# Selecting 256 cached keys per sequence: a bitwise search with counts on 128 rows in place of 32 rounds of eight maxima on 8 rows

## What was changed

The scores are made transposed and spread: row 8p+b holds the 128 keys of page p of sequence b, so 129 elements on each of 128 rows in place of 2056 on 8. A search fixes the 256th largest score bit by bit: in each of 32 rounds DVE counts per row how many scores reach a trial value, PE sums the 16 rows of a sequence by one matmul of one column and hands the totals back, and DVE sets or drops a bit. The rounds stand inside `scan(0)`, one ahead of each of its first 32 steps; on PE one half block of the input projection stands between two totals, so blocks 26 to 41 lie there (before: 26 to 37). Then `pick` settles ties, ranks the chosen keys, spreads them back to sequences with six matmuls and makes the gather's row numbers, beside blocks 42 and 43. Blocks 44 to 47 stand among the norms (before: 38 to 41), and 48 to 53 (before: 42 to 53) ahead of the prompt's attention, beside `scan(1)`. All 32 rounds of eight maxima are gone from the DVE program.

Cut to its core:

```diff
@@ PE: after block 25
     s5_in(0)
-    w_in_blocks(26, 12)
+    def counting(i, s):
+        seq = 26 + s
+        pe.wait_ge(bank_free[seq % 4], seq // 4 + 1 + i)
+        for c in range(2):
+            slot = (2 * seq + c) % 4
+            pe.wait_ge(w_in[slot], ((2 * seq + c) // 4 + 1) * 16 + i * 32)
+            for k in range(8):
+                m = mm(main[seq % 4][:, 0:T], ring[:, slot, k * P:(k + 1) * P], xn[:, 8 * c + k, :],
+                       start=c == 0 and k == 0, stop=c == 1 and k == 7)
+            m.then_inc(units, 1)
+            pe.wait_ge(count_ready, i * 8 + (2 * s + c + 1))
+            mm(side[0][:, 0:1], same_seq, n_over, start=True, stop=True).then_inc(total_ready, 1)
+    pe.wait_ge(bu_copied, 32)
+    with pe.Fori(0, 4) as i:
+        for s in range(4):
+            counting(i, s)
+    pe.wait_ge(ties_counted, 1)
+    mm(side[0][:, 1:2], same_seq, n_above, start=True, stop=True)
+    mm(side[0][:, 2:3], before_seq, n_equal, start=True, stop=True).then_inc(ties_placed, 1)
+    w_in_unit(42, 0)
+    pe.wait_ge(picked, 1)
+    mm(side[0][:, 3:4], before_seq, prefix[:, P:NK], start=True, stop=True)
+    mm(side[0][0:NS, 4:5], is_seq, above[:, P:NK], start=True, stop=True).then_inc(picks_placed, 1)
+    w_in_unit(42, 1)
+    pe.wait_ge(per_seq_ready, 1)
+    for h in range(2):
+        for g in range(3):
+            n = min(3, NS - 3 * g)
+            if h == 1:
+                pe.wait_ge(spread_used, g + 1)
+            mm(side[1 + g][:, 0:n * (NK + 1)], rank_of[:, h * P:(h + 1) * P],
+               per_seq[:, 3 * g:3 * g + n, :].rearrange("p b n -> p (b n)"), start=True, stop=True).then_inc(spread_ready, 1)
+        w_in_unit(43, h)
+    pe.wait_ge(spread_used, 6)
     for t in range(12):
-        if t == 0:
-            pe.wait_ge(bu_copied, 32)
         if t >= 4:
             pe.wait_ge(qstd_ready, t - 3)
         pe.wait_ge(qsq_ready, t + 1)
         mm(side[t % 4][:, 0:T], ones, sq[:, t % 2, :], start=True, stop=True).then_inc(qsum_ready, 1)
         if t % 3 == 2:
-            w_in_blocks(38 + t // 3, 1)
+            w_in_blocks(44 + t // 3, 1)
...
-    w_in_blocks(42, 12)
+    w_in_blocks(48, 6)
...
-    pe.wait_ge(sel_ready, 1)
-    for h in range(2):
-        m = nc.tensor.transpose(side[0][:, h * NS:(h + 1) * NS], sel[:, h * P:(h + 1) * P], ident[0:NS, 0:NS])
-    m.then_inc(selt_ready, 1)
-    pe.wait_ge(gix_ready, 1)
...
@@ DVE
+    def count_at(values, bound):
+        tsc(counted, values, bound, 0.0, ALU.is_ge, ALU.add, accum_out=n_over).then_inc(count_ready, 1)
+    def bisect(n):
+        dve.wait_ge(total_ready, n + 1)
+        total = side[0][:, 0:1]
+        if n == 0:
+            st.mark(tsc(sign, total, float(TOPK_S), 2.0, ALU.is_ge, ALU.mult))
+            st.link(tsc(target, total, float(TOPK_S), float(2 * TOPK_S - 1 - NPAGES * NK), ALU.is_ge, ALU.mult))
+            st.mark(tsc(sign, sign, -1.0, None, ALU.add))
+            st.mark(tsc(target, target, float(NPAGES * NK + 1 - TOPK_S), None, ALU.add))
+            st.link(v.memset(trial, 1 << 30))
+            st.link(tsc(signed, score, sign, None, ALU.mult))
+        else:
+            bit = 1 << (31 - n)
+            st.link(tsc(refused, total, target, float(bit), ALU.is_lt, ALU.mult))
+            st.link(stt(trial, refused, bit >> 1, trial, ALU.bitwise_or, ALU.bitwise_xor))
+        if n < 31:
+            count_at(signed, trial.bitcast(F32))
+    def pick():
+        st.link(tt(tau, trial.bitcast(F32), sign, ALU.mult))
+        st.mark(tsc(above, score, tau, 0.0, ALU.is_gt, ALU.add, accum_out=n_above))
+        st.link(tsc(equal, score, tau, 0.0, ALU.is_equal, ALU.add, accum_out=n_equal))
+        dve.sem_inc(ties_counted, 1)
+        st.link(v.tensor_tensor_scan(prefix, ones[:, 0:1].to_broadcast([P, NK]), equal, 0.0, ALU.mult, ALU.add))
+        dve.wait_ge(ties_placed, 1)
+        st.link(tsc(room, side[0][:, 1:2], -1.0, float(TOPK_S), ALU.mult, ALU.add))
+        st.link(tt(room, room, side[0][:, 2:3], ALU.subtract))
+        st.link(stt(equal, prefix, room, equal, ALU.is_le, ALU.mult))
+        st.link(tt(above, above, equal, ALU.add))
+        v.tensor_tensor_scan(prefix, ones[:, 0:1].to_broadcast([P, NK]), above, 0.0, ALU.mult, ALU.add).then_inc(picked, 1)
+        dve.wait_ge(picked, 1)
+        dve.wait_ge(picks_placed, 1)
+        st.mark(v.tensor_copy(by_rank[:, NK:NK + 1], page_row[:]))
+        st.mark(v.tensor_copy(new_in, side[0][0:NS, 4:5]))
+        st.mark(v.tensor_copy(seg_first, side[0][:, 3:4]))
+        st.link(tsc(by_rank[:, 0:NK], prefix, side[0][:, 3:4], None, ALU.add))
+        st.mark(tt(per_seq, is_seq.unsqueeze(2).to_broadcast([P, NS, NK + 1]),
+                   by_rank.unsqueeze(1).to_broadcast([P, NS, NK + 1]), ALU.mult))
+        st.link(tsc(rank_of, ranks, by_rank[:, NK - 1:NK], None, ALU.is_lt))
+        st.link(stt(rank_of, ranks, seg_first, rank_of, ALU.is_ge, ALU.mult))
+        dve.sem_inc(per_seq_ready, 1)
+        for h in range(2):
+            for g in range(3):
+                n = min(3, NS - 3 * g)
+                dve.wait_ge(spread_ready, 3 * h + g + 1)
+                got = side[1 + g][:, 0:n * (NK + 1)].rearrange("p (b n) -> p b n", n=NK + 1)
+                st.link(tsc(below[:, 0:n, :], got, rank[:, h:h + 1], None, ALU.is_le))
+                st.link(v.tensor_reduce(sel_col[:, 0:n], below[:, 0:n, 0:NK], AX.X, ALU.add))
+                st.link(tsc(sel_col[:, 0:n], sel_col[:, 0:n], float(PAGE - 1), rowoff[:, 0:1], ALU.min, ALU.add))
+                st.link(tt(gix[:, h, 3 * g:3 * g + n].unsqueeze(2), sel_col[:, 0:n].unsqueeze(2), got[:, :, NK:NK + 1], ALU.add))
+                dve.sem_inc(spread_used, 1)
+        dve.sem_inc(gix_ready, 1)
...
@@ DVE: inside scan(half, between=None); turn() also stands in its two later loops, 35 in all
+        turns = 0
+        def turn():
+            nonlocal turns
+            if between and turns < 32:
+                between(turns)
+            turns += 1
         fma(hh[:, :, :, SEQ:T], hs[:, tiles, :, 1:NS + 1], a1r, a1i, NS)
         for j in range(1, CH):
+            turn()
             fma(hh[:, :, :, NC * j:NC * j + NC], hh[:, :, :, NC * j - NC:NC * j], a1r, a1i, NC)
...
@@ DVE: the program after the prompt's own selection
-    def best_part(i, part):
-        if part == 0:
-            st.link(v.max(top8[0:NS, :], score[:]))
-        elif part == 1:
-            st.link(v.max_index(best_pos[:, 8 * i:8 * i + 8], top8[0:NS, :], score[:]))
-        else:
-            st.link(v.match_replace(score[:], top8[0:NS, :], score[:], NEG))
-    def best(count, i0):
-        for i in range(i0, i0 + count):
-            for part in range(3):
-                best_part(i, part)
-    dve.wait_ge(sc_copied, 5)
-    best(5, 0)
+    dve.wait_ge(sc_copied, 1)
+    st.link(tsc(score[:, P:NK], score[:, P:NK], new_keep, new_pad, ALU.mult, ALU.add))
+    count_at(score, 0.0)
     dve.wait_ge(bu_copied, 32)
-    scan(0)
+    scan(0, bisect)
     dve.wait_ge(hs_saved, 1)
     dve.sem_inc(scan_done, 1)
+    pick()
...
-        if t % 2 == 1:
-            best_part(5 + t // 6, t // 2 % 3)
     skip(0)
-    best(4, 7)
...
-        if u % 2 == 1:
-            best_part(11 + u // 2, 0)
-        else:
-            best_part(10 + u // 2, 1)
-            best_part(10 + u // 2, 2)
     normed(2 * NH - 1)
-    best_part(18, 1)
-    best_part(18, 2)
     skip(1)
-    best(6, 19)
     for m in range(8):
         dve.wait_ge(glu_tanh, m + 1)
         stt(proj[:, U + m, :], th[:, m % 2, :], 1.0, proj[:, QI + m, :], ALU.add, ALU.mult).then_inc(glu_done, 1)
-        if m % 3 == 1:
-            best(1, 25 + m // 3)
...
-            if n == 0 and j % 2 == 1 and 28 + j // 2 < TOPK_S // 8:
-                best(1, 28 + j // 2)
     branch(0, 0)
...
```

More of the change, by code:

```diff
@@ L57 @@
 AHEAD = 3
-NCONST = 4 * P + 4 * T + P + NS + NPAGES + NS * NH + NS
+NCONST = 4 * P + 4 * T + P + NS + NS * NH + NS + 2 * P + NS + 2 + TOPK_S + 2
 def ffn_steps(eng, split, finish):
@@ L125, in build @@
         kixf = sb("kixf", [P, 4 * NPAGES])
-        page_step = sb("page_step", [P, NS, NPAGES])
+        page_row = sb("page_row", [P, 1])
         rowoff = sb("rowoff", [P, 1])
-        score = sb("score", [NS, PAST + 8])
+        wide_ws = sb("wide_ws", [P, 2 * P - NS])
+        cut = sb("cut", [P, 16])
         qb = sb("qb", [P, 4, 32])
@@ L141, in build @@
         wq = sb("wq", [P, 2, NIH])
-        ws = sb("ws", [P, NS])
         kin = sb("kin", [P, 4])
         top8 = sb("top8", [P, 8])
-        best_pos = sb("best_pos", [NS, TOPK_S], U32)
         gix = sb("gix", [P, 2, NS], U32)
@@ L168, in build @@
         c1 = c0 + 4 * T + P + NS
-        page_first = consts[:, c1:c1 + NPAGES]
-        of_seq = consts[0:NS, c1 + NPAGES:c1 + NPAGES + 64]
-        of_seq_t = consts[0:64, c1 + NPAGES + 64:c1 + NPAGES + 64 + NS]
+        of_seq = consts[0:NS, c1:c1 + 64]
+        of_seq_t = consts[0:64, c1 + 64:c1 + 64 + NS]
+        c2 = c1 + 64 + NS
+        same_seq = consts[:, c2:c2 + P]
```

(94 more changed lines are left out.)

## What the kernel has to compute

```python
dots = einsum('bthd,bsd->bths', q_idx, k_idx_all)
score = einsum('bth,bths->bts', w_idx, relu(dots)) * IDX_SCALE
top_val, top_idx = lax.top_k(score, topk)          # topk = 256, n_keys = 2049
k_sel, v_sel = gather_kv(top_idx)                  # through the page table
logits = einsum('btkgd,btnkd->btkgn', qg, k_sel) * HEAD_DIM ** -0.5
o = einsum('btkgn,btnkd->btkgd', softmax(logits), v_sel)
```

## Where the time went without the edit

| | |
|---|---|
| time, median of 3 runs | 3623.52 us (3622.09 to 3626.08) |
| profiled execution, time / span | 3627.18 / 3625.4 us |
| granted TensorE clock, mean share of full speed | 0.955 |
| PE busy | 3409.9 us (94%) |
| DVE busy | 1978.8 us (55%) |
| ACT busy / POOL busy | 924.3 (25%) / 221.7 us (6%) |
| `max`, 64 of 8x2056 on DVE | 146.4 us |
| `max_index`, 64 | 146.0 us |
| `match_replace`, 64 | 145.4 us |
| DMA, mean | 146 GB/s |

### Its profile

How to read it: one execution, slowest core, us unless ns; L and a number is a source line. 1 busy time by engine, 2 the same in 40 slices (tenths; PEclk the granted TensorE clock), 3 DMA queues, 4 the chain that set the end, 5 groups by cost and what they waited for, 6 DMA issues and landing times.

```text
span 3625.4 us, 55150 instructions
## 1 busy us (share of the span) xinstructions
PE 3409.9 (94%) x21178; PEld 3081.4 (85%) x21178; DVE 1978.8 (55%) x2954; ACT 924.3 (25%) x1354; POOL 221.7 (6%) x235
## 2 busy tenths in 40 slices
PE   7999797889999999999989997978899999999999
PEld 5778676778899999999977785867788999999999
DVE  2169897841245554655421698978311455445553
ACT  1011301100035533333311203021100454333332
POOL 5030000030000000000040200000300000000000
PEclk9989899987999999999999898999889999999999
DMA  5333132352345554555443331423524555545553
GB/s 184 129 116 122 70 126 95 117 180 76 139 172 180 179 188 168 179 182 189 142 167 122 111 133 53 142 91 121 170 87 139 177 184 179 187 168 180 179 193 138
DMA packets 142189, 530.57 MB, mean 146 GB/s; under 512 B 19296, under 2 KB 20576, under 8 KB 141312
## 3 DMA queue, kind: packets, MB, share of 16 engines
q1 hardware_dynamic: 132512, 502.83, 40.0%
q0 software_dynamic: 9216, 25.18, 2.2%
q10 hardware_dynamic: 352, 1.11, 0.1%
HBM read 524.00 MB, written 5.05 MB: 146 GB/s over the span
## 4 chain that ended last, share of the span: by engine, by line
PE 37%; DVE 10%; issue 1%; POOL 1%; ACT 1%; DMA 0%; ACTq 0%; DVEq 0%; SPq 0%
PE main L397 8%; PE main L735 7%; PE main L737 7%; PE main L736 7%; PE main L708 3%; DVE tmp L1102 2%; PE main L421 2%; DVE best_pos L1159 1%; DVE score L1161 1%; DVE top L1157 1%; PE side L686 1%; DVE arena L1110 1%; PE side L497 1%; DVE arena L1135 0%; DVE arena L1111 0%
## 5 line engine op out<-in xcount | busy, mean ns | idle before, releaser
L1308 DVE TENSOR_TENSOR w_ffn_low<-ring,w_ffn_high 128x1024 fp32r<-128x1024 f32 (+1 forms) x480 | 638.5, 1331 | 485.6 <-ACT w_ffn_high L952 485.1
L397 PE MATMUL main<-xn,ring 128*128 128x264 f32 x3648 | 835.5, 392 | 7.6 <-DVE xn L979 7.1
L397 PEld LDWEIGHTS main<-xn,ring 128*128 128x128 f32 x3648 | 705.0, 194 | 135.7 <-issue 11.4
L735 PE MATMUL main<-x_ffn_high,w_ffn_high 128*128 128x264 f32 x2816 | 799.7, 284 | 2.2 <-issue 2.2
L736 PE MATMUL main<-x_ffn_low,w_ffn_high 128*128 128x264 f32 x2816 | 798.4, 284 | 0.0
L737 PE MATMUL main<-x_ffn_high,w_ffn_low 128*128 128x264 f32 x2816 | 798.0, 283 | 0.0
L952 ACT ACTIVATE w_ffn_high<-ring 128x1024 fp32r<-128x1024 f32 (+1 forms) x480 | 549.0, 1144 | 727.0 <-PE main L737 717.6
L735 PEld LDWEIGHTS main<-x_ffn_high,w_ffn_high 128*128 128x128 f32 x2816 | 531.1, 189 | 3.0 <-issue 3.0
L736 PEld LDWEIGHTS main<-x_ffn_low,w_ffn_high 128*128 128x128 f32 x2816 | 531.3, 189 | 0.0
L737 PEld LDWEIGHTS main<-x_ffn_high,w_ffn_low 128*128 128x128 f32 x2816 | 528.5, 188 | 0.0
L735 PE MATMUL main<-hidden_high,w_ffn_high 128*128 128x264 f32 x1408 | 402.5, 286 | 9.1 <-DVE hidden_low L1332 9.1
(11 more groups left out here) (261 smaller groups left out, 2661.7 us busy)
## 6 DMA issues: line engine op xcount, KB each, us to landing
ring<-in_w_up SPq DMA_DIRECT2D x352, 512.0 KB, 3.2
ring<-in_w_in SPq DMA_DIRECT2D x264, 512.0 KB, 3.2
ring<-in_w_down SPq DMA_DIRECT2D x128, 704.0 KB, 4.0
ring<-in_w_br SPq DMA_DIRECT2D x64, 512.0 KB, 3.2
ring<-in_w_out SPq DMA_DIRECT2D x64, 512.0 KB, 3.2
ring<-in_w_glu SPq DMA_DIRECT2D x16, 512.0 KB, 3.2
x<-in_x SPq DMA_DIRECT2D x1, 2112.0 KB, 8.4
out_x<-x SPq DMA_DIRECT2D x1, 2112.0 KB, 6.4
```

The lines of the kernel that those rows point to most:

```text
L397: m = mm(main[seq % 4][:, 0:T], ring[:, slot, k * P:(k + 1) * P], moving(kk), start=kk == 0, stop=kk == chunks * kts - 1)
L735: mm(out, wfh[:, slot, w], high[:, kk, :], start=kk == 0, stop=False)
L1308: tt(wfl[:, s, 0:cols], ring[:, s, 0:cols], wfh[:, s, 0:cols].bitcast(F32), ALU.subtract).then_inc(low_ready, 1)
```

## Measured

Change in run time: +1.6%.

| | before | after |
|---|---|---|
| time, median | 3622.71 us | 3680.44 us |
| ratio to before, 95% interval | | 1.0156 (1.0145 to 1.0167) |
| span of the profiled execution | 3625.4 us | 3675.4 us |
| granted clock, mean | 0.955 | 0.951 |
| PE busy | 3409.9 us | 3414.7 us |

What follows compares the result with a forecast made beforehand. PE (94% busy, fixed program) was taken to bound the kernel. Costs of 43 + 14 + 14 = 71 us per layer against gains of about 48 gave net +20 to +23, about +42 in the launch: 3664 us, range 3630 to 3692.

Steps and rivals of the forecast that it cites:

- The six blocks missing beside the second scan: In scan(1), six blocks instead of twelve beside unchanged DVE work: PE stands some 43 us longer per layer.
- The counts hide behind sixteen blocks: In scan(0), sixteen blocks take 115 us and hide the counts; a scan step with its count about 3.6 us.
- totals and spreads: On PE, the 32 totals, at no less than 0.30 us, and the spreads add about 14 us per layer.
- the scan steps after the last total: Three or four scan steps, then the chain of pick, follow the last total: an estimated 11 us of waiting.
- waiting around the spreads: Around the spreads, PE was estimated to wait 3 us per layer.
- The attention steps were slowed by the maxima: Attention steps slowed by DVE: 20 us of waits per layer, less 6.6 at scan(1)'s end, so a gain of 14.
- The gather can start early: The gather can start as soon as GLU is done: gains of 10 and 4 us per layer.
- Rotations: Ahead of the rotations, PE's waits of 9.5 us per layer counted as a gain.
- tails of norms and GLU and a shorter stretch at a low clock: In the norm and GLU tails, with a shorter stretch at a low clock, a gain of some 7 us per layer.
- The way to a faster time: Pick's and totals' waits mostly hidden, attention and gather stretches shrinking beyond their PE waits: near 3595 us; faster 0.10.

## Looking back

### Why the prediction came out right, and which of its terms did not

The main cause: DVE and PE were evenly matched in one part of the layer only, the state-space scan with the twelve projection blocks beside each half (90.0 and 91.8 us, DVE busy 87 and 89 of them). The maxima stood nearly everywhere else, beside work of PE that did not need DVE, so 437.8 us of them cost only 35.8 us: the kernel before, with all of them taken out, took 3588.3 us. The new search does far less work on DVE, about 46 us for the rounds, but it lies in a row from the first scan to the second. With eight projection blocks beside the rounds DVE set the pace and they cost 46.9 us, as much as their own length; the change put sixteen there and two beside the ranking, and took the six that this needed from the second scan, whose DVE work stayed the same. The runs make a ladder:

| kernel | time, us | step |
|---|---|---|
| before | 3622.7 to 3624.1 | |
| before, maxima taken out | 3588.3 | -36 |
| the new search without its rounds: ranking (pick) and early gather, 13 blocks beside the second scan | 3595.3 | +7 |
| the 32 rounds in | 3642.1 | +47 |
| the change as made: 16 blocks beside the first scan, 6 beside the second | 3680.4 | +38 |

So the rounds cost 47 us, and the order of the blocks that was made for them another 38. Taken the other way round it is much the same: without the rounds the change as made took 3639.6 us, so they cost 40.9 us in its order, and the order alone 44.3. The +7 is hardly clear of the noise, and it is a sum of large terms. In layer 2 ranking and row numbers add 23.0 us to the first scan (113.1 against 90.1 with the maxima out), the early gather takes 16.8 off the cached keys (44.6 against 61.4), and the rest nets to about 5 us less, mostly in the norms and rotations. The 36 us are not all that the maxima held up: with them out the gather still started after the eighth branch block, and holding the changed kernel's gather back to about that place cost 30.5 us.

The forecast of the time was right in its main mechanism and in part by luck in its number. PE, with its fixed program, did lose at the second scan and behind the counts what was forecast, but two terms of the gains were off by 12.5 and 8 us per layer, in opposite directions, and costs 5 us lower than forecast took up most of what was left.

Point by point:

- *The six blocks missing beside the second scan cost 43 us per layer.* As a wait this was exact: the wait at its end went from 6.6 to 50.4 us, 43.8 more. As what the order of the blocks costs it was half of the story. The second scan itself took 91.9 us against 91.8; the blocks had moved ahead and lengthened the first one. When they were given back, with eight blocks left beside the rounds, 38.3 us of the launch returned and not 86: the waiting moved into the first scan, where PE now stood 59.5 us in the launch for the counts, because there DVE and not PE set the pace (108.8 us busy of 115.9).
- *The counts hide behind sixteen blocks; totals and spreads cost 14 us, the scan steps after the last total 11, waiting around the spreads 3.* Right in sum, 28 against about 25. The counts hid (PE busy 121.15 of 121.20 us) and the totals cost 6.4 us; the wait was 10.3. Pick with its two blocks took 22.1 us, some 8 more than two blocks that run undisturbed (7.13 each in this trace); hardly any of that was waiting (PE busy 22.08 of 22.40), and 3.5 of it goes with the lower granted clock behind the wait, 0.85: without the rounds and without that wait the same piece took 18.6 us at 1.00. With the rounds alone taken out, the totals, the wait and this part of pick went, 20.2 us per layer, and the launch took 40.9 us less.
- *The attention steps were slowed by the maxima, gain 14 us per layer.* This is the term that failed: the attention got 1.5 us shorter. The waits of PE on DVE there were in the profile (20 us per layer, 13.7 without the one at the end of the scan), and DVE did run maxima there, but the first was not caused by the second: DVE stood at the masking of the next step, which needs PE, before it divided the last one, which PE needs. With these two operations exchanged the changed kernel took 3649.9 us, 30.5 less, and the waits were gone; with the maxima alone gone from the kernel before, they fell by 2.5 us in the launch.
- *The gather can start early, gain 14 us.* Mis-sized the other way: the stretch became 22.0 us shorter per layer (65.6 to 43.6). The sum took the waits that named the gather (9.7 and 4.1 us), and PE's idle time there did fall by 13.4 (13.8 to 0.4). What it left out is PE's busy time, which fell by 8.6 more (51.8 to 43.2): the granted clock in that stretch was 0.83 before and 0.98 after. With the gather held back the clock was 0.86 and the stretch 58.0 us.
- *Rotations 9.5 us, tails of norms and GLU and a shorter stretch at a low clock some 7.* The sum came near, for other reasons. Norms and rotations got 11.4 us shorter, 10.2 with the maxima alone taken out. GLU got 0.2 shorter. Another 3.6 us came ahead of the first scan, and not from the maxima: with them alone out that part took 268.9 us, against 268.4 before. The gains named add up to 44.5 and were called about 48; no term stands for the rest.

Gains predicted 48 us per layer and measured 38.8, costs predicted 71 and measured 65.6: the net was +26.8 instead of +20 to +23, and the time 3680 instead of 3664, inside the range. The way to a faster time that the prediction named was that the stretches around attention and gather shrink by more than their PE waits. That held only for the gather, by 8.6 us per layer, and did not pay for the search.

On the price of a round, the Trainium skill, "Perfetto Trace Analysis", section "Optimizing Scalar/DVE Operations", says that a DVE operation carries a fixed cost for reaching its data, about 60 ns on SBUF and 125 on PSUM, and that larger operations can help where the engine is saturated. It also says that the profiled time is about twice that cost; by this the two kinds would lie some 130 ns apart in a profile (an estimate from that section's figures). The trace shows 60 ns: the one-column operation that reads PSUM took 218 ns and that on SBUF 158, so it agrees with the plain figures and not with their double; the two also differ in what they compute. A round is one count and two such one-column operations, 0.72 us in all, and so half of it goes to operations that handle one element per row, placed in a stretch that DVE had already filled for 87 of 90 us.

### What to carry to other kernels

An engine's work is to be priced by where it stands: before replacing busy operations, find the stretches in which that engine and the bottleneck are both full, and keep new work out of them, however little it is. When work is moved so that the bottleneck looks covered in one place, look at the stretch it was taken from, and at what sets the pace in the place it went to; the time may stay and only the wait move. A wait on an engine is put down to an operation only after asking what that engine itself waited for just before.

### What the runs showed of the hardware

- Sums across the rows are cheap on PE when they follow a running block: the one-column fp32 matmul of a total, two records in the trace, took 0.11 to 0.13 us on the chain, against 0.35 us for the count on 128x129 that feeds it on DVE. In the timeline the pair took 0.28 us behind a running half block, and 0.38 us where PE had waited for the count and its weight loads began no sooner than the matmul.
- DVE's `max`, `max_index` and `match_replace` over 2056 elements took 2.27 to 2.29 us each on 8 rows; a count over 129 elements took 0.347 us on 128 rows.
- The granted clock fell to a mean of 0.75 in the second scan, in which PE was busy for 41.8 of 91.9 us, and was 1.00 with the blocks given back (92.8 of 92.8). The first half block after the wait took 6.08 us, later ones 3.56. Behind the shorter wait of 10.3 us ahead of pick the first half block took 6.45 us, and 3.67 where that wait was taken away.
